# Keeping the GELU of the gated expert sums in SBUF instead of a TensorE bank

**Profile.** The page is one execution under the profiler, slowest core; times in us unless marked ns, Lnnn a source line. Parts: engine busy times, 40 slices in busy tenths (PEclk is TensorE's granted clock), DMA queues, the critical chain, the costliest instruction groups (busy, mean ns, idle before and its releaser), DMA issues.

```text
span 1871.5 us, 38820 instructions
## 1 busy us (share of the span) xinstructions
PE 1843.8 (99%) x11090; PEld 1591.0 (85%) x11090; DVE 1381.0 (74%) x3018; ACT 1170.2 (63%) x2296; POOL 754.7 (40%) x586
## 2 busy tenths in 40 slices
PE   7999999999999999999999999999999999999998
PEld 6889888888888888778888998888888888888886
DVE  6864998888887666776647559987888966666666
ACT  5754666777776555555566446667777765555554
POOL 6551998677770000010063439967777500000000
PEclk9999999999999999999999999999999999999999
DMA  6345555444445575555542545554444455555554
GB/s 217 101 134 160 180 191 191 158 154 146 148 146 180 191 243 206 185 180 186 193 143 76 169 155 188 185 188 162 146 148 145 150 187 196 195 191 191 193 195 150
DMA packets 90500, 320.04 MB, mean 171 GB/s; under 512 B 10304, under 2 KB 11072, under 8 KB 90176
## 3 DMA queue, kind: packets, MB, share of 16 engines
q1 hardware_dynamic: 90432, 319.20, 49.9%
HBM read 318.11 MB, written 1.05 MB: 171 GB/s over the span
## 4 chain that ended last, share of the span: by engine, by line
PE 93%; DVE 3%; ACT 1%; issue 1%; POOL 1%; DMA 0%; SPq 0%; POOLq 0%; DVEq 0%; ACTq 0%
PE ps L919 26%; PE ps L921 13%; PE ps L994 12%; PE ps L996 12%; PE ps L997 12%; PE ps L941 5%; PE ps L892 2%; PE ps L890 2%; PE ps L895 2%; ACT work L1146 1%; PE ps L906 1%; PE ps L605 0%; PE ps L800 0%; PE ps L744 0%; POOL tab_lo L1431 0%
## 5 line engine op out<-in xcount | busy, mean ns | idle before, releaser
L919 PE MATMUL ps<-x_hl,tab_hi 128*128 128x512 f32 x2048 | 725.9, 399 | 0.0
L1492 POOL TENSOR_TENSOR tab_lo<-raw,tab_hi 128x512 fp32r<-128x512 f32 x448 | 575.2, 1298 | 254.6 <-ACT tab_hi L1272 167.0
L921 PE MATMUL ps<-x_hl,tab_lo 128*128 128x256 f32 x2048 | 571.4, 279 | 0.0
L2071 DVE TENSOR_TENSOR tab_lo<-raw,tab_hi 128x512 fp32r<-128x512 f32 x512 | 356.1, 697 | 256.2 <-ACT tab_hi L1384 254.7
L919 PEld LDWEIGHTS ps<-x_hl,tab_hi 128*128 128x128 f32 x2048 | 384.4, 188 | 89.8 <-DVE tab_lo L1965 0.3
L1272 ACT ACTIVATE tab_hi<-raw 128x512 fp32r<-128x512 f32 x504 | 316.0, 630 | 196.5 <-PE ps L921 195.5
L994 PE MATMUL ps<-tab_lo,w_hi 128*128 128x512 f32 x1024 | 399.4, 390 | 0.7 <-DVE w_lo L2111 0.7
L996 PE MATMUL ps<-tab_hi,w_hi 128*128 128x512 f32 x1024 | 398.5, 389 | 0.0
L997 PE MATMUL ps<-tab_hi,w_lo 128*128 128x512 f32 x1024 | 398.4, 389 | 0.0
L921 PEld LDWEIGHTS ps<-x_hl,tab_lo 128*128 128x128 f32 x2048 | 386.0, 188 | 0.0
L1384 ACT ACTIVATE tab_hi<-raw 128x512 fp32r<-128x512 f32 x512 | 320.2, 625 | 92.9 <-PE ps L997 92.2
(11 more groups left out here) (226 smaller groups left out, 2327.5 us busy)
## 6 DMA issues: line engine op xcount, KB each, us to landing
raw<-tab_u SPq DMA_DIRECT2D x256, 512.0 KB, 3.2
raw<-tab_v SPq DMA_DIRECT2D x256, 512.0 KB, 3.2
raw<-w_proj SPq DMA_DIRECT2D x64, 512.0 KB, 3.6
raw<-w_proj SPq DMA_DIRECT2D x16, 384.0 KB, 3.1
work<-cdft SPq DMA_DIRECT2D x8, 256.0 KB, 5.9
work<-sub_keys SPq DMA_DIRECT2D x2, 1024.0 KB, 4.9
work<-pmat SPq DMA_DIRECT2D x4, 304.0 KB, 5.2
x<-x_in SPq DMA_DIRECT2D x2, 512.0 KB, 3.8
```

What stands on the lines that cost most here:

```text
L919: mm(ps[:, s, :], hi, x_hl[:, 4 * h + k, :, :].rearrange("p a t -> p (a t)"), start=(h + k == 0), stop=False, skip_group_check=True)
L921: last = mm(ps[:, s, 0:256], lo, x_hi[:, 4 * h + k, :], start=False, stop=(h + k == 4), skip_group_check=True)
L1492: tt(half(tab_lo, s, h), half(raw, s, h), half(tab_hi, s, h).bitcast(F32), ALU.subtract).then_inc(lo_pool.sem, 1)
L2071: v.tensor_tensor(half(tab_lo, s, h), half(raw, s, h), half(tab_hi, s, h).bitcast(F32), ALU.subtract).then_inc(lo_dve.sem, 1)
```

**Starting point.**

| | before |
|---|---|
| time, median of 3 | 1877.42 us (1875.99 to 1878.51) |
| profiled execution: time | 1873.26 us |
| profiled execution: span | 1871.5 us |
| mean granted TensorE clock | 0.998 of full |
| TensorE busy (share of the span) | 1843.8 us (99%) |
| VectorE busy | 1381.0 us (74%) |
| ScalarE busy | 1170.2 us (63%) |
| GpSimd busy | 754.7 us (40%) |
| TensorE's share of the chain that ended last | 93% |
| GELU into a bank, line 1311 | x72, median 603 ns |
| multiplication from a bank, line 2019 | x72, median 692 ns |
| GELU into SBUF, line 1282 (earlier tiles) | x56, median 622 ns |
| subtraction of lower parts in SBUF, line 2071 | x512, mean 697 ns |

**Computes.**

```python
def block(args):
    xb, ib, gb = args                      # tokens, picked experts, gates (softmax)
    ue = jnp.take(u_tab, ib, axis=0)
    a = jax.nn.gelu(jnp.einsum('thkd,td->thk', ue, xb).astype(jnp.float32), approximate=False)
    ve = jnp.take(v_tab, ib, axis=0)
    return jnp.einsum('thk,thkd->td', (gb * a).astype(ve.dtype), ve)
```

**Change tried.** The GELU of a gated pair is written over its sum in `sums` (SBUF) and no longer into the first halves of the pair's banks; VectorE's multiplication reads it there. TensorE, before it writes a pair of banks anew, waits for VectorE's sum (`summed`) instead of VectorE's multiplication (`gated`). A slot of `sums` is now in use until the multiplication, so ScalarE waits for `gated` before it keeps the next part in that slot; for that the first gated quad of ScalarE's loop is taken out of the loop.

```diff
 def u_gates(i, first=False):
     for s in range(4):
         if s % 2 == 0:
-            pe.wait_ge(*(at(summed, l, i * 2 + s // 2 - 1) if first
-                         else at(gated, l, i * 2 + s // 2 - 1 - GATE0 // 2)))
+            pe.wait_ge(*at(summed, l, i * 2 + s // 2 - 1))
 def u_tail(i):
-            pe.wait_ge(*at(gated, l, i * 2 + s // 2 - 1 - GATE0 // 2))
+            pe.wait_ge(*at(summed, l, i * 2 + s // 2 - 1))
-def keep_part(n, bank, first=False):
+def keep_part(n, bank, first=False, slot_gated=False):
     act.wait_ge(*at(half_used, l, n * 4 + 2 * U0 + 4))
+    if slot_gated:
+        act.wait_ge(*at(gated, l, n - 1 - GATE0 // 2))
     if not first:
         act.wait_ge(*at(gelu_done, l, n - 1))
 def gelu_of_sums(n, bank):
     act.wait_ge(*at(summed, l, n + 1))
-    fn(ps[:, bank:bank + 2, 0:256], sums[:, bank // 2, :, :], ACT.Gelu).then_inc(gelu_done.sem, 1)
+    fn(sums[:, bank // 2, :, :], sums[:, bank // 2, :, :], ACT.Gelu).then_inc(gelu_done.sem, 1)
-def gate_quad(i):
+def gate_quad(i, first=False):
     gelu_of_sums(i * 2 - 2, 0)
     u_upper(i, 1)
-    keep_part(i * 2 - 1, 2)
+    keep_part(i * 2 - 1, 2, slot_gated=not first)
...
-    keep_part(i * 2, 0)
+    keep_part(i * 2, 0, slot_gated=True)
...
-with act.Fori(GATE0 // 4 + 1, GATE1 // 4) as i:
+gate_quad(GATE0 // 4 + 1, first=True)
+with act.Fori(GATE0 // 4 + 2, GATE1 // 4) as i:
     gate_quad(i)
 # tail_quad and the first V quad: keep_part(..., slot_gated=True)
 def gate_pair(n, bank, groups):
     dve.wait_ge(*at(gelu_done, l, n + 1))
     dve.wait_ge(*at(weighted, l, groups))
     pair = work[:, bass.ds(2 * n, 2), :]
-    v.tensor_tensor(pair, ps[:, bank:bank + 2, 0:256], pair, ALU.mult).then_inc(gated.sem, 1)
+    v.tensor_tensor(pair, sums[:, bank // 2, :, :], pair, ALU.mult).then_inc(gated.sem, 1)
```

More of the change, by code:

```diff
@@ L1361, in tail_quad @@
                     u_upper(i, 1)
-                    keep_part(i * 2 - 1, 2)
+                    keep_part(i * 2 - 1, 2, slot_gated=True)
                     u_upper(i, 2)
@@ L1387, in v_quad @@
                         if first and s == 1:
-                            keep_part(63, 2)
+                            keep_part(63, 2, slot_gated=True)
                         if first and s == 2:
```

**Forecast.** The prediction took TensorE, busy 40.00 of 40.00 us, to bound the gated stretch, with VectorE next at 35.81 us. Its terms summed to 1877.4 + 0 = 1877.4 us; it predicted 1877.2 us, range 1874.0 to 1880.0.

**Effect.** The edit cost 2.9% of the run time.

The changed kernel took 1931.78 us as the median of 4 runs (1930.72 to 1932.84), the kernel before 1877.38 us, now the median of 4 as well: a ratio of 1.0289, 95% interval 1.0275 to 1.0304, so 54.4 us slower. 1877.2 us had been forecast, in a range that ended at 1880.

What follows compares the result with a forecast made beforehand.

Steps and rivals of the forecast that it cites:

- TensorE's wait for the bank, which the change relaxes, ends last nowhere: Gated stretch, before a pair of tiles: the bank is free 0.26 us before TensorE could use it; gain 0 us.
- The multiplication with all operands in SBUF stays at about 690 ns: Gated stretch, VectorE: the multiplication keeps its length of about 690 ns, as line 2071's subtraction takes 697.
- If the multiplication cost 0.69 us more: Gated stretch: VectorE and GpSimd disturb each other, 0.69 us more each of 72 times, near 1885 us; chance of slower 0.08.
- The sum, 1877.4 + 0 us: Whole kernel: time before plus an expected gain of 0 us gives 1877.4 us.
- The GELU into SBUF and ScalarE's new waits cost nothing: Gated stretch, ScalarE: GELU 622 ns in place of 603, 1.4 us in all; waits cost only their issue; both hidden.

**Why the prediction was wrong.**

The main cause of the measured outcome: with the GELU in SBUF, both inputs of VectorE's multiplication lie in SBUF, and in the gated stretch it then waits for the GpSimd subtraction that is running. It took 1.67 us in place of 0.69, and VectorE's chain of dependent instructions, which had been as long as TensorE's work, became the longer one: one quad of the loop (four tiles, two pairs, two multiplications) took 16.17 us in place of 14.22. With one input put back into a TensorE bank and all else of the change kept (the product then leaves the GELU out), the kernel took 1875.1 us against 1875.5 before. With both inputs left in SBUF and GpSimd's subtractions cut to an eighth of their columns it took 1875.7 us. The Trainium skill, page "SBUF — State Buffer", section "Who interferes with whom", states that a VectorE instruction with two SBUF inputs contends with a GpSimd instruction that reads SBUF, and that the ports which they share are locked for one of the two. This case's trace agrees: a multiplication issued at 384.76 us, while a GpSimd subtraction ran from 384.60 to 385.88, ended at 386.43, 0.55 us after it, and so did all 60 long ones, to within 0.01 us.

Point by point:

- *TensorE's wait for the bank, which the change relaxes, ends last nowhere, so nothing is gained.* Right. With the relaxed wait and an undisturbed multiplication the ratio to the kernel before was 1.0000 (0.9990 to 1.0009).
- *The multiplication with all operands in SBUF stays at about 690 ns, as another subtraction of the same shape takes 697, so what is added lies beside the path and the sum has nothing for it.* This is the step that failed: beside GpSimd the multiplication measured 1666 ns, and it lies on the path. That row, line 2071, is of the V stage, where GpSimd is all but idle. The gated stretch has GpSimd busy 28 to 29 us of 40. The trace of before already held the answer. In layer 1's V stage 4 of these 512 subtractions were issued while a GpSimd instruction ran, and took 1.01 to 1.42 us. Two of them, each behind the GpSimd instruction that held it up:

```profile
797.64 0.88 POOL L1449 TENSOR_TENSOR work<-work,kc 128x320 f32<-128x320 f32 x1 [236.59 <-DVE w_lo L2111]
797.65 1.42 DVE L2071 TENSOR_TENSOR tab_lo<-raw,tab_hi 128x512 fp32r<-128x512 f32 x1 [0.18 <-ACT tab_hi L1384]
...
816.26 1.58 POOL L1445 TENSOR_TENSOR work<-work,kc 128x640 f32<-128x640 f32 x1 [8.99 <-DVE w_lo L2111]
817.16 1.22 DVE L2071 TENSOR_TENSOR tab_lo<-raw,tab_hi 128x512 fp32r<-128x512 f32 x1
```

  GpSimd ends at 797.64 + 0.88 = 798.52 us and the subtraction at 799.07; GpSimd ends at 816.26 + 1.58 = 817.84 and the subtraction at 818.38. All four end 0.55 us after GpSimd, to within 0.01, the same delay as in the changed kernel. The row's maximum of 1416 ns beside a median of 693 pointed there; its mean did not.
- *If the multiplication cost 0.69 us more, the 0.6 us or so that VectorE has free per pair would be used up, and the time would end near 1885 us.* This rival to the forecast, that VectorE and GpSimd disturb each other, had the right mechanism, and both its sizes were off. The multiplication grew by 0.98 us. And there was no slack to speak of: of the idle time, 0.27 us was the wait for the multiplication's own signal and, once in two pairs, another 0.6 us the turn of the loop. A quad took VectorE 14.22 us and TensorE 14.21, as its one-hot matmuls began at 402.10 and 416.31. The changed kernel's quad of 16.17 us less 2 x 0.98 us is 14.21 again, and in layer 2 16.13 less 2 x 0.98 is 14.17 against 14.21: VectorE was as critical as TensorE before the change, to within 0.04 us a quad, though busy only 89% of the time. Further VectorE instructions of about 1 us per pair, put behind an undisturbed multiplication but in front of VectorE's wait for its signal, cost 23 us; the same instructions with that wait made to wait for them cost 57 us, and this kernel, in which the multiplication doesn't collide with GpSimd, took 1933.5 us, close to the changed one's 1931.8.
- *The sum, 1877.4 + 0 us.* What it lacks is the 60 longer multiplications, 30 quads x (16.17 - 14.22) = 58.5 us, an upper bound, since in the first quad of each layer VectorE still waits on TensorE. From the first to the last one-hot matmul of a layer the traces show 249.3 us against 221.6 in layer 1 and 248.4 against 221.6 in layer 2, so 27.7 + 26.7 = 54.4 us, and another 1.0 us per layer from there to the first matmul of the V stage. By the medians the kernel lost 54.4 us. The rest of the span's 59.4 us lies in stages that the change does not touch, and is no more than the 4.1 us by which the profiled execution of the kernel before was faster than its median.
- *The GELU into SBUF and ScalarE's new waits cost nothing.* Right: the GELU took 631 ns in place of 603, and the kernel lost nothing when only they were left.

**What to carry to other kernels.**

Before an operand of a VectorE instruction moves from a bank to SBUF, count its SBUF inputs and look whether GpSimd is busy in that stretch; a duration from a stretch where GpSimd rests says nothing of one where it works. Read the maximum of a row beside its median, for the rare long one is often the case in question. Idle time of an engine is slack only where it waits for an engine that is slower than itself. Where it waits for its own signal or for the turn of a loop, the idle time is part of its path, and work added in front of the wait costs less than work that the wait is for.

**What the runs showed of the hardware.**

- One 512-column fp32 multiplication of VectorE with both inputs in SBUF took 0.69 us with GpSimd idle, 1.67 us when issued 0.16 us after the start of a GpSimd subtraction of 1.28 us, and 0.70 us beside GpSimd subtractions of 0.32 us. With one input in a bank it took 0.69 us beside the long ones too.
- The second of the two ended 0.55 us after the first, whatever the wait: the multiplications issued 0.03 us behind GpSimd's start took 1.80 us, those issued 0.18 us behind it 1.65.
- GpSimd pays as well: of two subtractions in a row the pair took 2.99 us in place of 2.54.
- What starts first keeps its length. At 797 us of the kernel before, shown above, GpSimd's 320 columns came first and took 0.88 us; here VectorE's subtraction came first and took its usual 0.69 us, and the same GpSimd instruction took 1.31:

```profile
805.84 0.69 DVE L2071 TENSOR_TENSOR tab_lo<-raw,tab_hi 128x512 fp32r<-128x512 f32 x1
805.96 1.31 POOL L1449 TENSOR_TENSOR work<-work,kc 128x320 f32<-128x320 f32 x1 [7.44 <-DVE w_lo L2111]
```

- The profile names what came last, and that can hide a tie. Before, the idle 0.87 us at layer 1's turn of the loop was put down to TensorE; after, the same 0.87 us was put down to VectorE's own multiplication.
- A GpSimd instruction that only writes SBUF did not disturb such instructions. In the kernel before, VectorE's subtractions of 512 columns with both inputs in SBUF took 0.69 us while GpSimd wrote constants for 6.85 us:

```profile
313.80 6.85 POOL L1498 MEMSET work<- 128x8064 f32 x1
...
316.32 0.69 DVE L1965 TENSOR_TENSOR tab_lo<-raw,tab_hi 128x512 fp32r<-128x512 f32 x1 [0.69 <-ACT tab_hi L1272]
```
